# Attention by pairs of heads in a two-layer diffusion backbone, with the differential subtraction in one VectorE pass

### Which function is being tuned?

```python
def token_mixers(u, uc, w_in, ..., need_ctx):
    p, pc = split(u @ w_in), split(uc @ w_in)
    oa, oca = neighborhood_attention(...)   # 4 heads of 64: 8 rows x 16 columns of latents (bias, mask) + context
    ob, ocb = conformer_conv(p[3], ...), conformer_conv(pc[3], ...)
    oc_, occ = gqa_attention(...)           # 4 query heads, 2 key/value heads of 64
    od, ocd = diff_attention(...)           # 4 heads: two softmaxes of width 32, one value of width 64
    return concatenate([oa, ob, oc_, od]), concatenate([oca, ocb, occ, ocd])   # context only in layer 0

def attend(q1b, q2b, kk1, kk2, vv):         # of diff_attention
    p1 = softmax_f32(einsum('bqhd,bshd->bhqs', q1b, kk1) * scale)
    p2 = softmax_f32(einsum('bqhd,bshd->bhqs', q2b, kk2) * scale)
    p = (p1 - lam * p2)
    o = einsum('bhqs,bshd->bqhd', p, vv)
    return rms_norm(o, dn_g) * (1.0 - lam_init)
```

### What does the change do?

Heads are worked in pairs. A pair's two score products use different row groups of TensorE's array (two times 64 rows, or 32 rows of the differential heads), straight from the queries and keys, so GpSimd's staging is gone; a reordering of columns of the input weights on the host puts the partners of a grouped-query pair on opposite halves. Scores have one PSUM buffer of three banks. VectorE writes the negated scores to SBUF and keeps their minimum in the same instruction; ScalarE's exponential then reads SBUF, in one of six buffers. VectorE takes the inverses, and for a differential pair adds the two weighted halves in one pass; GpSimd multiplies every head's probabilities by the inverse sum. Two heads are transposed as one run of twelve blocks in groups of four, into four PSUM banks, and copied by ScalarE and VectorE to one of three buffers. The two heads' value products go to different column groups and give the outputs with features on partitions, so that nothing is transposed back. The order of work on every engine is a list sorted by a position for each step, unrolled over all tiles of a layer, latent and context. The bias table comes through the weight ring; the eight modulation blocks of the context tiles are now spread over those tiles' pairs, with one PSUM bank instead of two.

In the diff a line of "..." stands for unchanged, removed or bookkeeping lines.

```diff
@@ -84,11 +84,11 @@
 TB_AT = TA_AT + TOK
 
 BIAS_DR = 14
-BT_AT = WORK_AT
-EX_AT = BT_AT + 4 * BIAS_DR * GRID_W
-PT_AT = EX_AT + 3 * TOK
-QST_AT = PT_AT + TOK
-OT_AT = QST_AT + 16 * P
+N_EX, N_PT = 6, 3
+PT_AT = WORK_AT
+EX_AT = PT_AT + N_PT * 2 * TOK
+MODT_AT = EX_AT + 4 * TOK
+MODC_AT = EX_AT + N_EX * TOK
 
 UTOK_AT = 0
 XT_AT = 4 * D
@@ -258,9 +247,11 @@
...
+        STREAM += [("bias", 0)] + [("mod", MOD_C + m) for m in range(8)]
...
+        STREAMS = [STREAM, [("in", 1, b) for b in range(IN_BLOCKS)] + [("bias", 1)] + [("out", 1, b) for b in range(OUT_BLOCKS)]]
+        EXP_SLOTS = ((4, 5, 0, 2, 3, 1, 6, 7), (0, 4, 5, 2, 3, 1, 6, 7))
+        SLOTS = [[0, 1, 2, 3] * 4 + [0, 1] + [2, 3, 0] * 3 + [2, 3, 1, 2, 3], [0, 2, 3, 1, 0, 2, 3, 1]]
...
@@ -330,47 +319,79 @@
...
+        A_PAIRS = (("G", 0), ("D", 0), ("D", 1), ("G", 1), ("N", 0), ("D", 2), ("D", 3), ("N", 1))
+        QUAD_OUT = (4, 6, 5, 0, 7, 1)
+        def sources(kind, g):
+            if kind == "D":
+                r = 64 * (g % 2)
+                return 7 + g // 2, 9 + g // 2, ((r, 32), (r + 32, 32)), (384 + 64 * g,)
+            if kind == "G":
+                return 4 + g, 6, ((0, 64), (64, 64)), (256, 320)
+            return g, 2 + g, ((0, 64), (64, 64)), (128 * g, 128 * g + 64)
...
+            at_l.pairs = [(kind, g, where, t) for where, t in tiles for kind, g in A_PAIRS]
+            at_l.heads = [(p, i) for p, (kind, _, _, _) in enumerate(at_l.pairs) for i in range(1 if kind == "D" else 2)]
+            at_l.quads = [(2 * q, at_l.pairs[at_l.heads[2 * q][0]][2:], QUAD_OUT[q % 6]) for q in range(len(at_l.heads) // 2)]
+            at_l.fills, at_l.fills_of = [], []
+            for q, (_, (where, _), _) in enumerate(at_l.quads):
+                n = 3 if where == "lat" else 1
+                at_l.fills_of.append(range(len(at_l.fills), len(at_l.fills) + n))
+                at_l.fills += [(q, j, "DVE" if (j == 1 if n == 3 else q % 2) else "ACT") for j in range(n)]
...
+        def pair_at(x):
+            return 4.0 / 3.0 * x
+        def fill_at(f):
+            q, j, _ = f
+            return pair_at(q) + 4.0 / 9.0 * j
+        MOD_LATE = range(MOD_C, MOD_C + 8)
...
@@ -435,7 +461,9 @@
...
+                if m in MOD_LATE:
+                    pe.wait_ge(sig["mod_ev"], m)
+                elif m >= 2:
...
@@ -597,106 +625,76 @@
...
+                at_l, s, s0 = A[l], at_sem, A[l].base
+                steps = [(p - 0.3, "scores", p) for p in range(len(at_l.pairs))]
+                steps += [(fill_at(f) + 2.1, "turn", i) for i, f in enumerate(at_l.fills)]
+                steps += [(pair_at(q) + 4.6, "values", q) for q in range(len(at_l.quads))]
+                if l == 0:
+                    steps += [(32.3 + 2 * x, "mod", x) for x in range(8)] + [(33.3 + 2 * x, "pick", x) for x in range(8)]
+                for _, what, i in sorted(steps):
+                    if what == "scores":
+                        kind, g, where, t = at_l.pairs[i]
+                        qt, kt, rows, _ = sources(kind, g)
+                        if i:
+                            pe.wait_ge(s["s_max"], s0["units"] + 2 * i)
+                        q0 = P * t if where == "lat" else LAT + P * t
+                        if where == "lat":
+                            cuts = [(0, LAT, TOK, LAT), (1, CTX, TOK, 2 * LAT), (0, 0, LAT, 0), (1, 0, CTX, TOK)]
...
+                            cuts = [(0, LAT, TOK, 0), (1, LAT, TOK, 512)]
+                        for n, (x, k0, k1, c0) in enumerate(cuts):
+                            r0, rn = rows[x]
+                            if n == 3:
+                                pe.wait_ge(s["s_half"], s0["lat"] + i + 1)
+                            mm = pe.matmul(psf[:, c0:c0 + k1 - k0], qk[r0:r0 + rn, qt, q0:q0 + P], qk[r0:r0 + rn, kt, k0:k1],
+                                           start=True, stop=True, tile_position=(r0, 0))
+                            if n == 0 and where == "lat":
+                                mm.then_inc(s["s_half"], 1)
+                        mm.then_inc(s["s_mm"], 1)
+                    elif what == "turn":
+                        q, j, _ = at_l.fills[i]
+                        h0, (where, _), _ = at_l.quads[q]
+                        if i >= 4:
+                            owner = at_l.fills[i - 4][2]
+                            done = evacuated(at_l, i - 4)
+                            pe.wait_ge(s["t_act" if owner == "ACT" else "t_dve"], done[0 if owner == "ACT" else 1])
+                        pe.wait_ge(s["p_norm"], s0["heads"] + h0 + (1 if where == "lat" and j == 0 else 2))
+                        for x in range(4):
+                            n = 6 if where == "lat" else 2
+                            y = 4 * j + x
+                            p, e = at_l.heads[h0 + y // n]
+                            mm = pe.transpose(ps[:, 3 + i % 4, P * x:P * x + P],
+                                              ex[:, (2 * p + e) % N_EX, P * (y % n):P * (y % n) + P], cst("ident"))
+                        mm.then_inc(s["t_mm"], 1)
+                    elif what == "values":
+                        h0, (where, _), _ = at_l.quads[i]
+                        n_act, n_dve = evacuated(at_l, at_l.fills_of[i][-1])
+                        pe.wait_ge(s["t_act"], n_act)
+                        pe.wait_ge(s["t_dve"], n_dve)
+                        if i:
+                            pe.wait_ge(s["o_ev"], s0["quads"] + i)
+                        ktiles = range(6) if where == "lat" else range(4, 6)
+                        for x, kt in enumerate(ktiles):
+                            for e in range(2):
+                                p, y = at_l.heads[h0 + e]
+                                v0 = sources(*at_l.pairs[p][:2])[3][y]
+                                c0 = P * (len(ktiles) * e + x)
+                                mm = pe.matmul(ps[64 * e:64 * e + 64, 7, 0:P], val[:, kt, v0:v0 + HD], pt[:, i % N_PT, c0:c0 + P],
+                                               start=x == 0, stop=x == len(ktiles) - 1, tile_position=(0, 64 * e))
+                        mm.then_inc(s["o_mm"], 1)
+                    elif what == "mod":
+                        mod_products(MOD_C + i, 2)
+                    elif what == "pick":
+                        mod_pick(MOD_C + i, 2, MOD_TOK["context"][i % 2])
+                pay()
+                pe.wait_ge(s["o_ev"], s0["quads"] + len(at_l.quads))
...
+                    pe.wait_ge(sig["mod_ev"], MOD_C + 8)
...
@@ -1012,59 +1010,30 @@
...
+                at_l, s, s0 = A[l], at_sem, A[l].base
+                steps = [(u // 2 + 0.8 + 0.05 * (u % 2), "exp", u) for u in range(2 * len(at_l.pairs))]
+                steps += [(fill_at(f) + 2.7, "turned", i) for i, f in enumerate(at_l.fills) if f[2] == "ACT"]
+                steps += [(pair_at(q) + 5.1, "out", q) for q in range(len(at_l.quads))]
+                for _, what, i in sorted(steps):
+                    if what == "exp":
+                        kn = TOK if at_l.pairs[i // 2][2] == "lat" else CTX
+                        act.wait_ge(s["s_max"], s0["units"] + i + 1)
+                        act.activation(ex[:, i % N_EX, 0:kn], ex[:, i % N_EX, 0:kn], ACT.Exp, scale=-1.0,
+                                       bias=negmax[:, i % 16:i % 16 + 1],
+                                       accum_out=sums[:, i % 16:i % 16 + 1]).then_inc(s["s_exp"], 1)
+                    elif what == "turned":
+                        q, j, _ = at_l.fills[i]
+                        act.wait_ge(s["t_mm"], s0["fills"] + i + 1)
+                        if q >= N_PT:
+                            act.wait_ge(s["o_mm"], s0["quads"] + q - N_PT + 1)
+                        act.activation(pt[:, q % N_PT, 512 * j:512 * j + 512], ps[:, 3 + i % 4, :],
+                                       ACT.Copy).then_inc(s["t_act"], 1)
+                    elif what == "out":
+                        _, (where, t), dst = at_l.quads[i]
+                        q0 = P * t if where == "lat" else LAT + P * t
+                        act.wait_ge(s["o_mm"], s0["quads"] + i + 1)
+                        act.activation(u[:, dst, q0:q0 + P], ps[:, 7, 0:P], ACT.Copy).then_inc(s["o_ev"], 1)
+                act.wait_ge(s["o_ev"], s0["quads"] + len(at_l.quads))
...
@@ -1360,93 +1329,78 @@
...
+                at_l, s, s0 = A[l], at_sem, A[l].base
+                dve.wait_ge(sig["c_y", l], since("c_y", l) + 1)
+                bt = bias_table(l).rearrange("p (h n) -> p h n", h=4)
+                last_biased = max(p for p, x in enumerate(at_l.pairs) if x[0] == "N" and x[2] == "lat")
+                n_self = [s0["own"]]
+                def own(ins):
+                    n_self[0] += 1
+                    ins.then_inc(s["self"], 1)
+                    dve.wait_ge(s["self"], n_self[0])
+                steps = [(u // 2 + 0.7 + 0.01 * (u % 2), "top", u) for u in range(2 * len(at_l.pairs))]
+                for p, (kind, _, _, _) in enumerate(at_l.pairs):
```

(160 more changed lines are left out.)

192 lines of the change are left out of this document (13 added, 179 removed).

### What did one profiled run look like?

How to read it: one execution, slowest core, us unless ns; L and a number is a source line. 1 busy time by engine, 2 the same in 40 slices (tenths; PEclk the granted TensorE clock), 3 DMA queues, 4 the chain that set the end, 5 groups by cost and what they waited for, 6 DMA issues and landing times.

```text
span 2396.6 us, 35456 instructions
## 1 busy us (share of the span) xinstructions
PE 2149.3 (90%) x15316; PEld 1357.1 (57%) x15316; DVE 776.6 (32%) x1328; ACT 500.7 (21%) x1072; POOL 139.2 (6%) x180
## 2 busy tenths in 40 slices
PE   6999989988986999999999499989989499988886
PEld 4656667765543666555566356556764266655553
DVE  3093566666133000000000225457662411111112
ACT  3002234432021111111111221224440211111112
POOL 0000020000000001111001000020000000000000
PEclk9999999999997999999999799989999799999999
DMA  9421230006155999999998311010002499999994
GB/s 367 161 106 36 86 156 1 0 35 247 55 226 212 368 372 375 379 364 373 380 379 311 121 57 71 36 66 1 0 10 96 167 426 426 427 427 426 427 426 196
DMA packets 44254, 526.83 MB, mean 220 GB/s; under 512 B 5328, under 2 KB 5328, under 8 KB 14032
## 3 DMA queue, kind: packets, MB, share of 16 engines
q1 hardware_dynamic: 34848, 488.52, 50.0%
q0 software_dynamic: 6960, 27.79, 3.8%
q10 hardware_dynamic: 2304, 8.39, 0.9%
HBM read 507.90 MB, written 16.78 MB: 219 GB/s over the span
## 4 chain that ended last, share of the span: by engine, by line
PE 65%; DMA 12%; DVE 9%; PEld 5%; issue 4%; ACT 4%; POOL 0%; ACTq 0%; DVEq 0%; SPq 0%; PEldq 0%; POOLq 0%
PE ps L803 21%; PE ps L503 10%; PE ps L808 7%; DMA u<-in_w_exp 6%; PE ps L627 6%; PE ps L674 4%; PE ps L724 4%; PE ps L654 3%; PE ps L521 2%; PE ps L897 2%; PE ps L470 2%; DMA ring<-in_w_exp 2%; PEld ps L521 1%; DMA arena<-in_w_exp 1%; PE ps L443 1%
## 5 line engine op out<-in xcount | busy, mean ns | idle before, releaser
L803 PE MATMUL ps<-ring,arena 128*64 128x256 f32 x3072 | 352.1, 386 | 16.1 <-ACT arena L1129 11.6
L803 PEld LDWEIGHTS ps<-ring,arena 128*64 128x64 f32 x3072 | 226.5, 139 | 135.4 <-issue 25.9
L803 PE MATMUL ps<-arena 128*64 128x256 f32 x2304 | 269.3, 390 | 16.4 <-DMA arena<-in_w_exp 13.7
L503 PE MATMUL ps<-u,ring 128*128 128x512 f32 (+1 forms) x800 | 277.2, 507 | 0.0
L803 PEld LDWEIGHTS ps<-arena 128*64 128x64 f32 x2304 | 169.3, 140 | 110.2 <-DMA arena<-in_w_exp 19.6
L503 PEld LDWEIGHTS ps<-u,ring 128*128 128x128 f32 x800 | 151.9, 190 | 124.2 <-issue 116.2
L627 PE MATMUL ps<-arena 128*128 128x256 f32 (+1 forms) x576 | 210.6, 487 | 8.6 <-POOL arena L1605 7.5
L1545 DVE SCALAR_TENSOR_TENSOR arena<-arena,ps 128x512 f32<-128x512 f32 x40 | 27.4, 685 | 563.8 <-ACT arena L1121 563.8
L674 PE MATMUL ps<-arena 128*128 128x128 f32 x1248 | 163.9, 279 | 22.8 <-DVE arena L1413 18.2
L674 PEld LDWEIGHTS ps<-arena 128*128 128x128 f32 x1248 | 151.2, 191 | 47.6 <-DVE arena L1413 33.9
L724 PE MATMUL ps<-u,ring 128*128 128x512 f32 (+1 forms) x384 | 145.6, 537 | 7.8 <-DVE u L1455 7.8
(11 more groups left out here) (180 smaller groups left out, 2071.7 us busy)
## 6 DMA issues: line engine op xcount, KB each, us to landing
ring<-in_w_exp SPq DMA_DIRECT2D x96, 2048.0 KB, 16.0
arena<-in_w_exp SPq DMA_DIRECT2D x72, 2048.0 KB, 16.0
ring<-in_w_mod SPq DMA_DIRECT2D x24, 2048.0 KB, 10.5
u<-in_w_exp SPq DMA_DIRECT2D x24, 2048.0 KB, 16.7
ring<-in_w_in SPq DMA_DIRECT2D x10, 2048.0 KB, 13.3
ring<-in_w_out SPq DMA_DIRECT2D x4, 2048.0 KB, 9.5
u_rows<-arena ACTq DMA_DIRECT2D x10, 512.0 KB, 2.6
arena<-in_rpb POOLq DMA_DIRECT2D x2, 1792.0 KB, 12.5
```

Of the source, the lines that this page charges most:

```text
L503: mm = pe.matmul(ps[:, bb, 0:n], w[:, k, P * ct:P * ct + P], u[:, k, t0:t0 + n], start=k == 0, stop=k == KD - 1)
L803: mm = pe.matmul(ps[64 * c:64 * c + 64, bank, cols:cols + 256], stationary(k, i), w[i][:, k, 256 * c:256 * c + 256], start=k == 0, stop=k ...
```

### How fast was the old version?

| what | value |
|---|---|
| median of 3 runs | 2397.31 us (2393.10 to 2404.62) |
| the profiled execution | 2398.39 us, span 2396.6 us |
| granted TensorE clock, mean | 0.963 of full speed |
| TensorE busy | 2149.3 us (90%) |
| VectorE busy | 776.6 us (32%) |
| ScalarE busy | 500.7 us (21%) |
| GpSimd busy | 139.2 us (6%) |
| DMA | 526.83 MB, mean 220 GB/s |

### What did the forecast say?

Attention was taken as TensorE-bound. Eight latent tiles x 11 = 88 us, plus 15 to 20 us from context tiles, minus about 10, leaves about 95 us saved: 2303 us expected, range 2255 to 2355.

### Faster or slower?

The kernel now needs 6.9% less time.

The changed kernel takes 2232.57 us (median of 4 runs, 2226.91 to 2237.28) against 2395.20 us for the kernel before beside it: ratio 0.9315, 95% interval 0.9279 to 0.9352, so 163 us less. The forecast was 2303 us, 2255 to 2355: the direction is right, the forecast gain much too small.

The account below looks back on a forecast made before the run.

Parts of the forecast that it names:

- TensorE was what bounded attention: Attention before the change: in layer 1 four latent tiles take 217.0 us, with TensorE busy for 198.4.
- both halves would overlap: Scores share TensorE by row halves, values by column halves; without row overlap a tile takes 55 us or more, kernel about 2415.
- the length of a tile after the change: Latent attention tile: from some 53 us to 42 us, 11 us saved in each of 8 tiles, 88 us.
- TensorE's work: Per latent tile with both halves shared: 8 x 1.46 + 12 x 1.3 + 6 x 1.5 = 36 us.
- VectorE with its stalls on the exponentials: Per latent tile: 16 maxima at 0.96, four subtractions at about 1.0, copies and exponential stalls, some 38 us by estimate.
- Coupling: Latent tile: the scores' one PSUM buffer couples TensorE and VectorE, so 42 us was taken.
- The transposes: TensorE in a latent tile: twelve transposes of a head at about 1.3 us each.
- GpSimd stays hidden: Latent tile: GpSimd's 12 scalings, at most 1.7 us each by the mask addition, stay hidden.
- Context tiles, 15 to 20 us: Layer 0's two context tiles, 75 us with TensorE busy for 63.6, save 15 to 20 us.
- Minus 10 us for filling the pipeline and for late weights: About 10 us of gain lost to pipeline filling and weight transfers that layer 0's output projection waits for.

### Why was the prediction right in direction and wrong in size?

**The main cause of the result.** A latent tile of attention went from 52.0 to 35.17 us. Eight of them are 134.6 of the 166.2 us between the two traces, and most of that is TensorE's array shared by two heads. With the scores over the full array alone the kernel took 2291.95 us (+59), with the two heads' value products in turn alone 2248.35 (+16), with both 2328.56 (+96 of the 163 us gained); each of the three is one timing. Attention by itself (in each layer from the first score to the norm behind the differential heads, both layers together) took 505.4 us before, 357.7 after and 449.5 with both undone: 91.8 of its 147.7 us are gone. The other 55.9 are not isolated; with both undone TensorE still has 3.7 us less work in a tile than before, and 2.6 us less waiting. That TensorE was what bounded attention, and that both halves would overlap, the forecast had right.

**The step that failed: the length of a tile after the change.** The forecast put TensorE's work in a tile at 36 us and VectorE's, with its stalls on the exponentials, at 38 us. It let the two delay each other because the scores have one PSUM buffer, and took 42 us, a gain of 11 us a tile and 88 us in all. Measured: 35.17 us, 16.8 a tile, 134.6 in all. The mechanism was right, and three terms were too large:
- VectorE with its stalls on the exponentials is 32.3 us, not 38: 25.5 busy and 6.8 waiting for ScalarE. The 38 was an estimate with no figure of its own for the stalls. These 5.7 us are most of the 6.8 between 42 and 35.17.
- Coupling adds 2.6 us in which VectorE waits for TensorE, where the forecast had put 4 on top. The two together are 34.9 of the tile's 35.17 us.
- TensorE's work is 30.6 us, not 36. The transposes were priced at 1.3 us for the six of a head, 15.6 us a tile, a figure that no row showed; they take 10.1. The trace before already has 40 heads of six in 37.9 us, 0.95 each:

```profile
L654 PE MATMUL ps<-const,arena 128*128 128x128 f32 x240 | 37.9, 280 | 4.2 <-DVEq L1404 3.0 <-DVE arena L1432 1.1
```

That VectorE's loop, the larger of the forecast's two terms, paces a tile after the change is shown by the run with a second VectorE pass behind each subtraction: four passes of 1.02 us lengthened a tile by 4.2 to 4.5 us and the kernel to 2269.93 us, although VectorE sat idle for 10 us of it. Extra TensorE work shows by its place: 8.9 us more in the scores, for which VectorE's next maxima wait, cost 7.4 us a tile; 5.4 us more in the value products cost 2.8.

**GpSimd stays hidden: right, at a wrong price.** Its scalings take 2.2 us each, not the 1.7 that the forecast gave as the most, and fill 26.3 us of a tile; cutting them to 64 columns left the steady tile at 35.17 us. The room is 8.8 us: with the subtraction on GpSimd in three passes it was busy for 43.0 us of a 45.5 us tile and the kernel took 2328.81 us. Keeping that subtraction in one pass on VectorE is worth 96 us against this, though the pass sits in VectorE's critical loop. It is no part of the 163 us: the kernel before subtracted in one VectorE pass of the same length as well.

```profile
L1402 DVE SCALAR_TENSOR_TENSOR arena<-arena,rsum 128x768 f32<-128x768 f32 x12 | 12.2, 1019 | 0.4
```

**Context tiles, 15 to 20 us: right.** Layer 0's attention beyond its four latent tiles went from 76.9 to 61.3 us, with filling and draining in it. The forecast gave no working for its figure, so the match may be luck.

**Minus 10 us for filling the pipeline and for late weights: not there.** Filling and draining cost 2.5 us more in layer 1, and the stretch from layer 0's output projection to its first expert is 1.1 us shorter.

**Not forecast: 16.4 us between layer 0's first expert and layer 1's first score.** 5.3 us are GpSimd's staging of the queries ahead of layer 1's attention, for which the first score used to wait. 9.6 us lie in the expert products, whose code is unchanged: 558.8 us before, 549.2 after.

```profile
755.30:1314.10 558.80, 553.94 (x6234) 336.78 (x6234) 33.74 (x48) 85.34 (x218) 54.60 (x44) 0.98 0.93 360
...
670.10:1219.30 549.20, 544.32 (x6234) 332.37 (x6236) 33.70 (x48) 85.27 (x218) 54.61 (x44) 0.99 0.95 367
```

In the trace before, the granted TensorE clock is down to between 0.66 and 0.84 in eight windows of 5 us there. These are six falls, each right behind one of seven waits of 0.69 us for ScalarE between two experts; the 64 products behind such a wait took 8.81 us with the fall and 7.13 without, so the six cost 10.1 us. The trace after has the same seven waits and 7.13 us behind each. The altered kernels, all with the new attention, took between 549 and 557 us for the same stretch. What triggers the falls is open, and nothing ties their absence to the new attention. The last 1.5 us lie between the last expert and layer 1's input projection.

### What carries over to other kernels?

For a pipeline between engines, write out the longest cycle of one stage (who waits for whom until the same buffer is used again), with every wait in it priced from a row, and take that as the pace. Here 1.02 us more in it cost 1.02 us or a little more each time, an engine outside it (GpSimd, 26.3 of 35.17 us) cost nothing in a steady tile, and one that is in it for part of its work (TensorE) cost between half and most of what was added. An instruction moved to an idle engine must be priced with that engine's own rows: here the same subtraction took VectorE one pass of 1.02 us and GpSimd two passes of 4.0 us together. Price every repeated instruction from a row, the short ones too: 72 transposes a tile at the wrong price were 5.5 us of 36.

### What did the runs show of the hardware?

- Two products on different row groups in float32 (64 or 32 rows, each of 768 columns) took 1.56 us; over the full array, in turn, they took 2.75 to 2.85 us, so sharing was 1.8 times as fast, not 2. Two sets of value products on different column halves took 1.53 us against 2.45 in turn, 1.6 times. The Trainium skill, "TensorE: Matmul & The Clock Gate", Part 3, says that tiles of different row or column groups run concurrently; this case agrees.
- On GpSimd a multiplication of 128x768 by a column of scalars, one tensor in, took 2.20 us, longer than the addition of two such tiles (1.81 us). The Trainium skill, "GPSIMD Engine Reference", Engine selection, puts operations of two inputs at about half VectorE's speed and those of one input at about line rate. The first agrees (1.81 against 1.02 us for VectorE's fused pass over two such tiles). The second does not (2.20 against 0.95 us for VectorE's pass over one such tile that scales it and keeps the minimum): here the measurement decides.
- One GpSimd instruction, the addition of the mask to the bias table, took 7.75 us in layer 0 and 28.59 us in layer 1, where VectorE worked on the convolution beside it. No run isolates this, and nothing waited for it here; a price taken from one place need not hold in another.

```profile
L1546 POOL TENSOR_TENSOR ring<-ring,const x2: 7751/18170/28589, 304.8 to 1352.6; 128x3584 f32<-128x3584 f32 x2
```
